# Key chunks transposed four at a time, query products one block behind, in a decoder layer on one core

### Which function is being tuned?

```python
def moba_sample(q, k, v, cache_k, cache_v, page_table):
    ...
    k_full = cache_k[page_table[:, : j * ppb]].reshape(b, j, MOBA_BLOCK, h, hd)   # 8 blocks of 256 keys
    kmean = jnp.mean(k_full.astype(jnp.float32), axis=2)
    gate = jnp.einsum("bqhd,bnhd->bqhn", q.astype(jnp.float32), kmean)
    _, idx = lax.top_k(gate, n_sel)                                               # 3 blocks of each query
    ...
    l_sel = selected_logits(q, k_sel, t, idx, slopes)
    return attend_merged(l_sel, v_sel, l_own, v_own)
```

### What does the change do?

Two slots of pages are kept, both in `kv`; the room of the third becomes a second set of four `ktb` buffers. A unit's four chunks are transposed one after the other, then comes the head attention's step, and then the four products of the unit before. `block_logits` follows one unit later, and the spread of the decays into `Pv`, which the stage behind waits for, stands behind the last `block_logits`. The first pages, the value buffers and the two parts of `wout` are loaded in another order.

```diff
-KU = 12
+KU = 8
...
-        ktb = shaped(wflat[:, 12288:12288 + 4096], 4, 2, 512)
-        extra = wring[:, 0]
+        ktbs = [shaped(wflat[:, at:at + 4096], 4, 2, 512) for at in (0, 12288)]
+
+        def ktb(m):
+
+            return ktbs[m // 4 % 2][:, m % 4]
...
         def k_unit(n, x):
 
-            slot = (0, 2, 1)[n % 3]
-            return kv[:, 4 * slot + x] if slot < 2 else shaped(extra[:, 2 * x:2 * x + 2, :].rearrange("p a b -> p (a b)"), 2, 512)
+            return kv[:, 4 * (n % 2) + x]
 
         def v_quad(q):
-            return (q + 2) % 4
+            return q % 4
...
-            for n, t in ((1, 3), (0, 5), (2, 6)):
+            for n, t in ((0, 5), (1, 6)):
                 eng.wait_ge(*released(("in", t)))
                 k_step(eng, half, n, 8 * n)
...
-            with eng.Fori(1, 5) as i:
-                for k in range(3):
-                    eng.wait_ge(s_kt, i * 24 + (8 * k - 16))
-                    k_step(eng, half, k, i * 24 + 8 * k)
-            eng.wait_ge(s_kt, 8 * 13)
-            k_step(eng, half, 15, 8 * 15)
+            with eng.Fori(1, 8) as i:
+                for k in range(2):
+                    eng.wait_ge(s_kt, i * 16 + (8 * k - 8))
+                    k_step(eng, half, k, i * 16 + 8 * k)
...
-            for g in (1, 0):
-                sp.wait_ge(s_PV, 32 - 2 * g)
+            for g in range(2):
+                sp.wait_ge(s_PV, 30 + 2 * g)
...
-                if c % 2 and m > 2:
-                    logits(m - 3)
-                    logits(m - 2)
-            logits(4 * 2 * NBLK - 2)
-            logits(4 * 2 * NBLK - 1)
+                if c == 3 and n:
+                    for x in range(4):
+                        logits(4 * (n - 1) + x)
+            for x in range(4):
+                logits(4 * (2 * NBLK - 1) + x)
...
-                if m >= 4:
-                    act.wait_ge(s_qk, m - 1)
-                nc.scalar.copy(ktb[:, m % 4, 0, :], ps[2 * (m % 2)][:, :]).then_inc(s_ktA, 1)
+                if m >= 8:
+                    act.wait_ge(s_qk, m - 5)
+                nc.scalar.copy(ktb(m)[:, 0, :], ps[2 * (m % 2)][:, :]).then_inc(s_ktA, 1)
...
-                if m % 4 == 1 and n:
-                    block_logits(n - 1)
-                    if n == NBLK:
+                if m % 4 == 1 and n > 1:
+                    block_logits(n - 2)
+                    if n == NBLK + 1:
                         selection(0)
...
-                elif n == 2 * NBLK - 1:
-                    v.tensor_copy(Pv, G9.unsqueeze(2).to_broadcast([P, NPROB, P])).then_inc(s_gbc, 1)
+            block_logits(2 * NBLK - 2)
             block_logits(2 * NBLK - 1)
+            v.tensor_copy(Pv, G9.unsqueeze(2).to_broadcast([P, NPROB, P])).then_inc(s_gbc, 1)
```

More of the change, by code:

```diff
@@ L532, in k_step @@
             for x in range(4):
-                page(eng, table + 2 * x + y, k_unit(k % 3, x)[:, y, :], 0, s_kv[y][4 * (k % 3) + x])
+                page(eng, table + 2 * x + y, k_unit(k % 2, x)[:, y, :], 0, s_kv[y][4 * (k % 2) + x])
         def v_step(eng, half, q, table):
@@ L957, in logits @@
                     ins = mm(ps[4][32 * b4:32 * b4 + 32, 0:BLK], Qbd[:, c, 4 * (n // NBLK) + b4, :],
-                             ktb[:, c, b4 // 2, (b4 % 2) * BLK:(b4 % 2 + 1) * BLK],
+                             ktb(m)[:, b4 // 2, (b4 % 2) * BLK:(b4 % 2 + 1) * BLK],
                              start=(c == 0), stop=(c == 3), tile_position=(0, 32 * b4))
@@ L1020, in _ @@
                             for y in range(2):
-                                pe.wait_ge(s_kv[y][4 * (n % 3) + 2 * pair + x], 16 * (n // 3 + 1))
+                                pe.wait_ge(s_kv[y][4 * (n % 2) + 2 * pair + x], 16 * (n // 2 + 1))
                         for y in range(2):
@@ L1802, in _ @@
                 dve.wait_ge(s_kt, 2 * m + 2)
-                if m >= 4:
-                    dve.wait_ge(s_qk, m - 1)
-                v.tensor_copy(ktb[:, m % 4, 1, :], ps[2 * (m % 2) + 1][:, :]).then_inc(s_ktD, 1)
+                if m >= 8:
+                    dve.wait_ge(s_qk, m - 5)
+                v.tensor_copy(ktb(m)[:, 1, :], ps[2 * (m % 2) + 1][:, :]).then_inc(s_ktD, 1)
                 n = m // 4
-                if m % 4 == 1 and n:
-                    block_logits(n - 1)
-                    if n == NBLK:
+                if m % 4 == 1 and n > 1:
+                    block_logits(n - 2)
+                    if n == NBLK + 1:
                         selection(0)
```

### Where does the old version spend its time?

How to read it: one execution, slowest core, us unless ns; L and a number is a source line. 1 busy time by engine, 2 the same in 40 slices (tenths; PEclk the granted TensorE clock), 3 DMA queues, 4 the chain that set the end, 5 groups by cost and what they waited for, 6 DMA issues and landing times.

```text
span 926.1 us, 18029 instructions
## 1 busy us (share of the span) xinstructions
PE 865.3 (93%) x6658; PEld 742.8 (80%) x6658; DVE 503.8 (54%) x984; ACT 317.9 (34%) x503; POOL 100.3 (11%) x180
## 2 busy tenths in 40 slices
PE   6599999999999999989999858998999999999996
PEld 3298989898997997977676425666759999999995
DVE  1645454445336677366776746566347545654333
ACT  1533333333325326454446201000236333433311
POOL 2000000000011001042222313220310000000011
PEclk9799999999999999999999979999999999999998
DMA  9978878785444652288887899893867445544301
GB/s 313 367 257 283 310 243 306 244 300 203 169 147 165 249 206 92 92 269 281 263 279 243 312 319 358 281 333 125 276 211 251 137 144 175 181 159 145 107 1 52
DMA packets 122466, 204.82 MB, mean 221 GB/s; under 512 B 7564, under 2 KB 56998, under 8 KB 122274
## 3 DMA queue, kind: packets, MB, share of 16 engines
q1 hardware_dynamic: 105600, 164.26, 51.8%
q0 software_dynamic: 11328, 37.27, 11.7%
q10 hardware_dynamic: 5474, 2.39, 1.0%
HBM read 199.01 MB, written 4.88 MB: 220 GB/s over the span
## 4 chain that ended last, share of the span: by engine, by line
PE 82%; DVE 5%; DMA 5%; SPq 3%; ACT 2%; issue 2%; ACTq 1%; POOLq 0%; POOL 0%; DVEq 0%
PE bank L717 19%; PE bank L719 19%; PE bank L718 18%; PE bank L681 8%; PE bank L957 3%; PE bank L997 2%; PE bank L699 2%; SPq L574 2%; DMA wring<-in_w_ada 2%; DMA wring<-in_ffn_up 2%; ACTq L1457 1%; DMA kv<-in_cache_v 1%; PE bank L765 1%; PE bank L1131 1%; PE bank L1144 1%
## 5 line engine op out<-in xcount | busy, mean ns | idle before, releaser
L717 PE MATMUL bank<-hn_rounded,kv_rounded 128*128 128x288 f32 x928 | 278.2, 300 | 11.5 <-DVE wring_rounded L1532 7.2
L718 PE MATMUL bank<-xs_rounded,kv_rounded 128*128 128x288 f32 x928 | 275.5, 297 | 0.0
L719 PE MATMUL bank<-hn_rounded,wring_rounded 128*128 128x288 f32 x928 | 274.8, 296 | 0.0
L1532 DVE TENSOR_TENSOR wring_rounded<-wring,kv_rounded 128x1024 fp32r<-128x1024 f32 (+1 forms) x164 | 187.2, 1193 | 92.2 <-ACT kv_rounded L1261 92.1
L1261 ACT CAST kv_rounded<-wring 128x1024 fp32r<-128x1024 f32 (+1 forms) x164 | 158.3, 1026 | 176.5 <-PE bank L719 115.0
L717 PEld LDWEIGHTS bank<-hn_rounded,kv_rounded 128*128 128x128 f32 x928 | 175.8, 189 | 21.7 <-issue 14.6
L719 PEld LDWEIGHTS bank<-hn_rounded,wring_rounded 128*128 128x128 f32 x928 | 176.5, 190 | 0.0
L718 PEld LDWEIGHTS bank<-xs_rounded,kv_rounded 128*128 128x128 f32 x928 | 176.1, 190 | 0.0
L717 PE MATMUL bank<-region_rounded,kv_rounded 128*128 128x288 f32 x352 | 104.3, 296 | 0.5 <-DVE modT L1521 0.5
L718 PE MATMUL bank<-region_rounded,kv_rounded 128*128 128x288 f32 x352 | 103.8, 295 | 0.0
L719 PE MATMUL bank<-region_rounded,wring_rounded 128*128 128x288 f32 x352 | 103.5, 294 | 0.0
(11 more groups left out here) (253 smaller groups left out, 972.4 us busy)
## 6 DMA issues: line engine op xcount, KB each, us to landing
wring<-in_ffn_up SPq DMA_DIRECT2D x44, 1024.0 KB, 7.7
wring<-in_w_ada SPq DMA_DIRECT2D x36, 1024.0 KB, 10.5
wring<-in_ffn_down SPq DMA_DIRECT2D x16, 1024.0 KB, 7.4
kv<-in_cache_v SPq DMA_DIRECT2D x64, 256.0 KB, 4.9
kv<-in_cache_v POOLq DMA_DIRECT2D x64, 256.0 KB, 5.1
wring<-in_w_in SPq DMA_DIRECT2D x14, 1024.0 KB, 7.6
kv<-in_cache_k SPq DMA_DIRECT2D x44, 256.0 KB, 4.6
kv<-in_cache_k POOLq DMA_DIRECT2D x44, 256.0 KB, 4.8
```

The lines of the kernel that those rows point to most:

```text
L717: nc.tensor.matmul(out, hi, rhs_hi, start=start, stop=False)
L718: nc.tensor.matmul(out, hi, rhs_lo, start=False, stop=False)
L719: return nc.tensor.matmul(out, lo, rhs_hi, start=False, stop=stop)
L1532: v.tensor_tensor(wringR[:, slot, c, :], wring[:, slot, c, :], whiR[:, u % 2, c, :], ALU.subtract).then_inc(s_wlo, 1)
```

### How fast was the old version?

| | |
|---|---|
| median of 3 runs | 930.44 us (930.21 to 930.99) |
| the profiled execution, its time | 927.79 us |
| its span in the profile | 926.1 us |
| TensorE busy, of the span | 865.3 us (93%) |
| VectorE, ScalarE busy | 503.8 us (54%), 317.9 us (34%) |
| DMA, mean over the span | 221 GB/s |
| TensorE busy in 410 to 490 us | 80.0 of 80 us |
| DMA in 410 to 490 us | 255 to 288 GB/s |

### What was predicted before the run?

TensorE's order of work was taken to bound the key stage; 5.3 us of new waits against 4.6 us gained, with little from earlier values, was netted as plus 0.5 us: 930.9 us, between 927.3 and 934.5.

### Faster or slower?

Slower: a run takes 0.56% more time than it did.

| | before | changed |
|---|---|---|
| median of 22 runs each | 930.29 us (926.51 to 937.30) | 935.32 us (929.35 to 945.19) |
| the profiled execution, its time and span | 927.79 us, 926.1 us | 937.98 us, 936.3 us |
| first product of the first feed-forward part, in the profile | 44.3 us | 47.7 us |
| first key transposes to the first product of the next stage | 116.8 us (402.00 to 518.81) | 119.7 us (405.69 to 525.34) |
| from there to the end of the span | 407.3 us | 411.0 us |

The ratio of after to before is 1.0056, with a 95% interval of 1.0034 to 1.0078: slower by about 5 us. The profiled execution of the changed kernel is a long one.

The account below looks back on a forecast made before the run.

Parts of the forecast that it names:

- a gain of 4.6 us: Key stage: one round of transposes and products per block instead of two, 0.31 us less per block, 4.6 over 15 blocks.
- 5.3 us of new waits: Key stage: four new TensorE waits, for pages 1.5 us, ScalarE's copies 1.5, VectorE's sums 0.9 and the decays' spread 1.4.
- The late pages: Key stage, at the start and after block 9: only 9 to 10 us of room for page requests and landing, 1.5 us.
- The copies: Around block 13: ScalarE paces the copies, and transposes four at a time meet this harder, 1.5 us.
- The bank and the spread: End of key stage: last four products wait for VectorE's sums, 0.9 us; TensorE waits for the later decay spread, 1.4 more.
- the earlier values: Behind the key stage: values requested about 2 us sooner, little expected, since a VectorE and ScalarE chain to the state load follows.
- The strongest way to slower: Key stage: pages land late in most blocks, one block's room never being enough, 0.4 us each, giving 935 us.

### Why was the prediction wrong?

**The main cause.** The changed kernel took 935.32 us instead of 930.29 because the room of the third page slot was taken away. A unit's pages are then asked for only when the unit two before has been transposed; a page takes 4.9 us to land, and the transposes wait for it. Two slots put into the kernel before, without the new order of transposes and products, took 937.75 us beside 930.77, a ratio of 1.0056 like that of the whole change. With only half of each page loaded, so that a page landed in 2.5 us and nothing waited for one, the same kernel took 931.50 us and the changed kernel 931.61 us, while the kernel before with half pages took 931.52 us. What the change does besides adds up to nothing that these runs can tell from zero; they are uncertain by some 0.3%, 3 us.

**Where the sum failed.** The prediction set a gain of 4.6 us against 5.3 us of new waits and took every microsecond of the key stage as one of the whole time. Two steps failed. The gain was 2.1 us. And the stage became 2.8 us longer, but the kernel 5: for the rest, which goes with a lower clock of TensorE, the sum had no term.

**The gain, "0.31 us less per block, some 4.6 us".** The mechanism was right, the size was not. Fewer changes between transposes and products made a unit 0.21 us shorter in the first part of the stage (7.91 to 7.70 us) and 0.28 us in the last. In the first part the weight loads of 32 transposes in one go, 3.55 us, took 0.09 us more than two times 1.73, which the prediction didn't reckon with. Over the stage TensorE was busy 112.1 us instead of 114.2, a gain of 2.1 us (111.4 us with half pages). What else is missing of the 4.6 us stays open.

**The late pages, put at 1.5 us.** In the key stage this size was right: 1.4 us in the changed kernel (its stage with whole pages against half pages, 119.65 and 118.20 us), 2.0 us with two slots in the kernel before. In the changed kernel the waits came at the start and after the tenth unit, as forecast; in the other all four came in the last units. What failed is the step from there to the end, where a microsecond of wait was priced as a microsecond of time. The 2.0 us of the two slots became 5 us by the ratio and 7 us by the medians, and the mean granted clock of an execution fell from 0.977 to 0.9715; in the changed kernel it fell to 0.9725. That is 0.0045 of 935 us, by an estimate 4.2 us of full-speed time, not all of it on the path.

**The copies, put at 1.5 us.** The prediction expected ScalarE's copies to hold up the transposes more around block 13. There TensorE waited for them 2.1 us instead of 1.7. Another 0.7 us of waits for copies came at the start, where no products lie between the transposes; the prediction had none there.

**The bank and the spread, put at 0.9 and 1.4 us.** The last four products were to wait for VectorE to read their bank, and the next stage for VectorE's spread of the decays. Both waits were there: 0.96 us, and 2.58 us against 0.97 before. Their cost in the whole time is too small to be seen: the late spread alone, put into the kernel before, took 931.70 us beside 930.77, a ratio of 1.0007 (0.9983 to 1.0032), and putting it earlier in the changed kernel won nothing visible (935.99 us).

**"I expect little" of the earlier values.** They were requested 1.5 us sooner after the first key transposes (107.1 us instead of 108.6), and no gain shows.

**"The strongest way to slower", pages late in most blocks, 935 us.** That this gave the measured time is luck: in the profiled execution pages were late in two units, not in most.

**What is not settled.** How a short wait for pages leads to more time at the lower clock, and whether it takes a wait at all. In the kernel before, 20 transposes more in the middle of the stage, 2.2 us of busy time and no wait for a page, gave a ratio of 1.0046 (1.0019 to 1.0073) and a mean clock of 0.9735. So the loss may largely be the delay as such. In single profiles the clock fell behind a wait of 0.97 us with two slots (the first value products took 3.32 us) and stayed up behind an equal wait in the kernel before (1.92 us). The lower clock also came far behind the key stage: with two slots the granted clock was 0.50 from 644 to 652 us, where the kernel before had 1.00; the longest profiled execution, of the kernel with the late spread (941.84 us), had 0.50 from 648 to 656 us. These are one trace of each kernel only.

### What carries over to other kernels?

A buffer slot is worth the time from the last reader's end to the last landing of the next load, with the last request of the group counted; here that is some 10 us, 5 until the last request and 5 to land, against 9 to 12 us of room. Where the room is that close, a slot must not be paid with a smaller saving elsewhere. When two kernels differ by half a per cent and each varies by one or two, compare the medians and the mean granted clock of many executions, since one trace of each can show the opposite order: here a kernel with a median of 935.99 us was profiled at 928.95 us, and one with 931.70 us at 941.84 us. To find out whether late loads matter, halve the loads, and give the kernel before the same cut as the control.

### What did the runs show of the hardware?

Most of the spread between executions of one kernel goes with TensorE's clock. Of the changed kernel's 22 executions, those with a mean granted clock of 0.979 took 929.35 to 930.91 us and those at 0.970 and below 935.45 us and more. In the windows the granted clock is 1.00 or 0.50 for whole stretches, the levels 2.4 and 1.2 GHz; the first value products took 1.92 us at the one and 3.64 us at the other.

The Trainium skill, "TensorE: Matmul & The Clock Gate", section "Part 1: The HAM clock gate (the "warmup" mystery)", gives these two levels, and says that the same kernel meets the change of clock at another point from run to run. The runs here fit this: the mean granted clock was 0.961 to 0.979 in the executions of the changed kernel. Where the changes lay was seen in one execution of each kernel only.

Not expected was how short a wait can come before a fall. These are the first product behind the key stage and the first value products, in the kernel before with two page slots:

```profile
521.09 0.36 PE L1046 MATMUL bank<-region,const 128*128 128x8 f32 x2 [0.97 <-DVE region L1742]
...
522.32 3.32 PE L994 MATMUL bank<-kv,const 128*32 128x512 f32 x16
```

The same place after an equal wait, in the kernel before with 20 more transposes in the key stage:

```profile
520.85 0.36 PE L1052 MATMUL bank<-region,const 128*128 128x8 f32 x2 [0.97 <-DVE region L1748]
...
522.09 1.92 PE L997 MATMUL bank<-kv,const 128*32 128x512 f32 x16
```

In the first the granted clock fell to 0.50 before 523 us, in the second it stayed at 1.00. So the length of the wait just before doesn't by itself tell whether the clock falls.
